# Per-layer embedding and its projection weights: from the FFN buffer into the weight ring

### What does this kernel compute?

```python
for i in range(DEPTH):
    h = rmsnorm(x, norm_mix_gain[i])
    z = h @ w_in[i]                       # 3072 columns: three mixers (RG-LRU, HGRN2, short conv)
    ...
    x = x + y @ w_out[i]
    x = x + conv_ffn(rmsnorm(x, norm_ffn_gain[i]), ffn_w_up[i], ffn_conv_w[i], ffn_w_down[i])
    gate = jax.nn.sigmoid((x @ ple_w_gate[i]).astype(jnp.float32))
    x = x + (gate * (p[i] @ ple_w_proj[i]).astype(jnp.float32)).astype(dt)
return rmsnorm(x, final_norm_gain)
```

### Which lines change?

The embedding tile becomes ring unit `G_PT`, the projection weights two ring units `G_PP(0)` and `G_PP(1)` of 512 output columns each. `PP` (and `PPL` in the last pass) reads them from their slots; the slot of the embedding and of the second half are free after the last projection step, that of the first half after the fourth. The stream has 119 units for a tile instead of 116. The semaphore and the two transfers outside of the ring are gone. All three lists of steps, and the orders of the input projections, are made anew; in them the `p` steps stand closer together.

```diff
-G_PP = 116
+G_PT = 116
+def G_PP(h): return 117 + h
...
-GN = [1024] * 76 + [768, 640, 768, 640] * 8 + [1024] * 8 + [2048]
+GN = [1024] * 76 + [768, 640, 768, 640] * 8 + [1024] * 8 + [0, 1024, 1024]
...
+    if kind in ("PP", "PPL"):
+        return [G_PT, G_PP(0)] if s == 0 else [G_PP(1)] if s == 4 else []
...
-    def wpp(t):
-        return a_buf[:, 16:20, :].rearrange("p j t -> p (j t)") if t < NTL - 1 else y6[:, 0:4, :].rearrange("p j t -> p (j t)")
-
-    def pT(t):
-        return a_buf[:, 20:22, :] if t < NTL - 1 else y6[:, 4:6, :]
...
-        return s_fg, FGI[t, "PG", g - 108]
+        if g < 116:
+            return s_fg, FGI[t, "PG", g - 108]
+        return s_fg, FGI[t, "PP", 3 if g == G_PP(0) else 7]
...
         def PP(t, n):
-            if n == 0:
-                e.wait_ge(s_pT, 32 * (t + 1))
-            wv = wpp(t).rearrange("p (k n) -> p k n", k=2)
+            pT = embedding(t, n == 0)
+            wv = projection(t, n // 4, n % 4 == 0)
             pst = take(FBANK[t, "PP", n], s_xp, 8 * t + n + 1)
             for k in range(2):
-                i_ = mm(pst[:], wv[:, k, 128 * n:128 * n + 128], pT(t)[:, k, :], k == 0, k == 1)
+                i_ = mm(pst[:], wv[:, k, 128 * (n % 4):128 * (n % 4) + 128], pT[:, k, :], k == 0, k == 1)
...
-            src = w_d[l][128 * GOFF[g]:128 * GOFF[g + 1]].rearrange("(p n) -> p n", p=128)
-            e.dma_start(out=wbf[sl][:, 0:n], in_=src).then_inc(s_wld[sl], 16)
+            if g == G_PT:
+                e.dma_start(out=wbf[sl][:, 0:1024].rearrange("p (k t) -> p k t", k=2),
+                            in_=p_d[l][:, tile_slice(t)].rearrange("(k p) t -> p k t", p=128)).then_inc(s_wld[sl], 16)
+            else:
+                src = w_d[l][128 * GOFF[g]:128 * GOFF[g + 1]].rearrange("(p n) -> p n", p=128)
+                e.dma_start(out=wbf[sl][:, 0:n], in_=src).then_inc(s_wld[sl], 16)
...
-            if g == (G_PG(PLE_AT) if t < NTL - 1 else G_UP(PLE_LAST, 0)):
-                if t < NTL - 1:
-                    e.wait_ge(s_fg, FGI[t, "D", KC - 1])
-                else:
-                    e.wait_ge(s_mg, MGI[t, "O", KC - 1])
-                e.dma_start(out=pT(t), in_=p_d[l][:, tile_slice(t)].rearrange(
-                    "(k p) t -> p k t", p=128)).then_inc(s_pT, 16)
-                e.dma_start(out=wpp(t), in_=w_d[l][128 * GOFF[G_PP]:128 * GOFF[G_PP + 1]].rearrange(
-                    "(p n) -> p n", p=128)).then_inc(s_pT, 16)
```

Of the lists, the last TensorE rows show the manner of it (the last mixer and output projection, then the second-last embedding, then the last FFN and embedding):

```diff
-SDDqtNzSDtDPtDDNSXzXDNhPDhDXDhrDDOOOOOOOOggpfppgpgggggppppUUUUUUUUUUUUUUUUUUUUUUDDzDDDDDDDDDDDDDDJLLJJJLJLJLJL
-JLJJLLJJLJLJLJLJLLZLZ
+DSDqzSNDttDPtDDNDSXPzhDXNXhDhDrDDOOOOOOOgOgfggggppppggppppUUUUUUUUUUUUUUUUUUUUUUDDzDDDDDDDDDDDDDDJLLJJJLJJLJJL
+LJJLLJJLJLJLLJLJLLZLZ
```

More of the change, by code:

```diff
@@ L28 @@
 NW = 12
-PLE_AT = 1
-PLE_LAST = 8
 X1_AT = 5
@@ L72 @@
 PE_SEQ = """
[L73 to L77, removed]
@@ L78 @@
-mDtDSDqNStDtPDDNXSXIIPDNDIhhDXIhDrDIOODIOIOOOOOIIggGgIgpGIfgIgGgppIpgpIpppIIUUUUUUUIUUUIUUUIUIUIIIIUUUUUUUDDDm
-DSDqDtDDttDNSIPNDIXSIDPNDXhDXhDIhDrDIOIIOIOgGgOOpOOOpggIGpgggIpgIpGfppIIIIUUUpIUUUUUIIUUUUIUUUIUUUUUUIUIIDIDDD
-SDDqtNzSDtDPtDDNSXzXDNhPDhDXDhrDDOOOOOOOOggpfppgpgggggppppUUUUUUUUUUUUUUUUUUUUUUDDzDDDDDDDDDDDDDDJLLJJJLJLJLJL
-JLJJLLJJLJLJLJLJLLZLZ
+mIIIIIIIIIIIGGGIIIIIIIIIIIIIStNmSqNtPtSINXPXhhIXIhIIrIIIOOOOOOOOGIGGIfIIIUUUUIUUUIUIUIIUUUUIUUUUIIIIIUUUUUDDDm
+DDSDDttNSDqtDPDDXIIhNSXIPNIDhDXDhDrDIOIOIIOOOOOIOIggGfgGIgIUggggUppGIppIIpIpIppIUUUUIUIIUUIUUUIUUIUUUUUUUUDDmD
@@ new lines @@
+DDStDDtNStDqNPDDSDPDNXDXXhDhIIhIDrDIIOOIOOIIOOIOOgGggGgfIgIIgGggIUUpppIpppIIppUUUIUUUUUIUIIIUUUIIUIUUUUUUUDDDD
+DSDqmtDtNSDPtDDNXSDXPDNIhXhIIDhIDrDDIOOIOOIOOOgOgIfgGgIIgGgggUUpIpGpppIpppIUIUUIUIIUUIIUUUUIIUIUIUIUUUUUUUDDDD
+DmSDtDtNtqSDPDNDSDPNDDXIXhIDXDhhDrIIIOOOOIOOgIIOOIIggggGIGfGgIIIggUpUppIppIpppUUIUUIUUUIUUIUIUUIUUIIUUUUUUDDDm
+DDSDDtqDtSNPNtDDXSXIINIPDDXhhDIhDrDIDIOIOOOOIOIOgOggGgGIIfggGggIppIpppIppIIUpUUUUUIIUIUUUUUUIUIUIIIUUUUUUUDDDm
+DDSDDqtDNSDNttPDIXIXISDhPDhNDXDhDrDIIOIIOOIOGgOggOgIOgOgGIgGIfIgIIUpUppppIppIIpUUUUUUIUUUUIUUIUUUIUUUUIUDIIDDD
@@ L93 @@
-lUlVIVleeeIIyyyyyyyyszkxxxxkxxyyybyyybykyhzhjjhwjrrrraHHHfHffHfHfHfHfpfpippppppUUVyVUUVVUUVUyVUVUyVUVUVUVVUUVV
-UyUVUyVUyVVUUVUVUyyVVzHHHHHHHHPPPYYPYPYPPYPYYPPYPYPPYYPPPZYYYYYZ
+mmmmmmmmnIIIdduddIIuIuIIIIdgggqIdllIaIIIeelIIIIIeqmmmImImmmmnkskxxxxkxxbbhIhjjIhjIwIrrrrIIuuffffuffgIggffiIUIU
+IVVUUIVUVUVUVIUIIVVUVUUVUVqUVUIIVIaUVUIVUVIqImVmmmUUIVmmUVmUIVmUlVVlenleekksxxxxkxxbbhIIjIhjhwIjrrrrHHIHufIfff
+HHHfuffHfIHIppgigpIpUppppuIUgIIIVUIVUVIUVIIUVdUVUVUIIVUVUVUVUIqVUIVqmmVmUUVIUVmUVUaVmmUVmUmVUlVVlenleekkksxxxx
@@ new lines @@
+xxbbhhjhjIIwIjrrrrHHIHIuHffufHfIHHHffIffpgppgpiuIpIpIppUgUIVIUVUVVUUVIVUUVUVIUIVVIUIVUIUqVUVIVUqImVmmmIUmUVaUm
+VUVIUVUVlUVVlleemmesnkkxxxxhkxxbbhIjhjIIwjIrrrrHIuHufHfIHfHHfHffHpffppgiIppgIpppUUuIgVIVUIUIVIUVIUVVUUVUIIIVUV
+UVUVIIVUqVUUqIVmVmUmmUVUIVIVUmmUVUmVmUalVVlelenekkksxxxxxxbbhhIjhIwjjrrHrrHHIHIHHIufffIHufHffpIIfppufpgpIggpiI
+ppUIUIVUVUVIUVUVUIVUIVUIVVUUVUIVVIUUqIVUVUVqImmmImUVVUUIVmmVUUVmmUVlVleenlaeskkxxxxxxbbkhhIIIhwjjIjrrrrHHHIfIu
+HHufHffHffHpIppgfpgfIuippgIppIIUUVUVUVIUIIVVUIUVVUUVUVUVUVIIUqVIUIVUVImmmVmUmmUqVVUmUVmUVUValUIVVenlIleeskxxkx
@@ L95 @@
+xxxkbbhIhIIjhwjjrrrrHHIHIHuHfHufHIfHpgpffpufppIgpfIfgpiIpUUIIIVIUVUVVUUVVUIUVUVUIIVUVUVUqVUVUVUVUVVUIUVVUIUIIV
+UlIVVlleeyyyyIyyeyqyszykkxxxxxxbkyybyyyyyhjzhahjjwrrrrHHHfffHfHfHHfHpffpippppppUUVVUUVyUVVUUyVUVUVUVyUVyUVUVUV
+yVUUVUVUVUVUVUyVUyVyVHzHHHHHHHPPPPPYPYPPYPYYPPYPYYPYYPPYYPZYYYYZ
 """
 DVE_SEQ = """
-AAAAhhhhhhhdhcccdvsdddgdddvsgkgipAAAkAkhhhhpyyhRhhhpRmnnnoaaavbbbcvcOOOcOBOBOOBOBffffffffsUUVUVUVVUUViUVUVUVUV
-UVUVVUUVVUUVsUAAAVVUVUVUVUAUVVggDkDghpkDkphhhDhyyRhhhpDmnRnnodDaaaDbbbcOcvOOcBOvOBOBDOsOsBPfffPPPfffffUPPUPPVU
@@ L99 @@
[L99 to L103, removed]
@@ L104 @@
-hkDyyhhhhhhpRmDpnnnDRoaaDaDbbbcOvcvODOcBOPOBOPOOPBPBPPPffffffffUUPVVUUiVVUUVUVUVUVUVsVUUVUVVUVUVUVUVUUVsVUUVUV
-VgggkDkkpDDyypzzzzzzzRzmDpnnDnRozDzaaazbbbzOOzBOOOBDDOBOOBPzPPPffffffffPPPPUUzVVUUVVUVUVUVUVUVUVUUVVUUzVVUVUVU
-UVVUVUUVUVVDzDzzzzDzzzDDDDDLLLLLLLLLLLLLLLLZZZZZZZZZZZZZZZZ
+AAAAhhhhhdhhhcccdddddddvsgvsgikgkkAApAAphhhhyhyhhhpRmRnnnoaavabbbccvcOOOOBOBOOOBBffffffffsUUVVUUVUVUVVUUVVUVUU
+VUVsUVUVVUiVUUVAAVUUVAVUVUUAVVgDgkgDpkkhpDhhhhDyyRhhhpmRDnnnoDaaDabbbcOcOBvOvOcBOOBOODBssffffffffUPPPPPPPPUVUV
@@ new lines @@
+UVdiVUUVUVVUVUUVUVUVUVUVVUAVUVUVAUVUAVUVUAUVVgDgkgDkpkDphhhDRyyhpDRhmhnhhnnoDaaDabbbcOvOcOBOvDBOOcOBOBsfffffff
+fUPPPPPPPPVUUVUVVUUVVUVUVUUVisUVVUVUUVUAAVVUVUAVUVUVUVUUVVgDggkApDkkhDyphhyRDDhhphhhRmnnDnoaaDabbbccOOOOvBBOOD
+BOcOBvffffffsffUPPPPPPPPUVUVUVUsVUVVUUVUVUVVUiUVVUUVUAVVUAUVUVVUAVUVUAUVVgDgkDgpkkhhpDhyDyRDhphhhhRmDnnnoDaaaD
+bbbOOcOOcBOcvOBOvsOBsBffffffffPUPPPPPPPUVUVUViVUVUVUUVUVVUUVUVUVUVVUVUAAUVVUUVVAUVUUAVVgDgkkDhghpkhhyypDhRhhhp
+mDnnRnDoDaaDavbbbcOcOcOOBBvOODsBOOBfffffPPPPPPfffPPUUVUVUiVUVUVUVUVUVVUUVUVUVUsVUAVAVUUVVAUVUVUAVUUVVgDkhggDph
@@ L107 @@
+kkDhypyhhhhhRmnDnpnDRoaDDaabbbcOvcOvBODOcOBOOBOBffffffffiPUPPPPPPPUVUVUVVUUVVUVUUsVUVVUVUVUVUVUVUUVVUUVVUVUUsV
+VgggDkkpkDpyDyzzzzzDzzRmpRznDnnoDzaaabbbOOODzzBOOBOzDBOzOBffffffffzPPPPPPPPUUzVVUUVUVVUVUVUVUVUVUVUzVUUVVUVUVU
+VUUVVUVUUVVDDzzzzzDzDzDDDDLLzLLLLLLLLLLLLLLZZZZZZZZZZZZZZZZ
 """
@@ L119 @@
 PE_IN = """
[L120 to L127, removed]
+abcvqsukmjwtlxfedghirpno
+mubawxvcstjldkferhqpogni
+buacvmwxtskheljidofqnprg
+acbmuwxvstjldkeigpqfhrno
+bcamvuwxtsnedlijrqhkfgpo
+avumbcwxstjlkfgeodqrpihn
+abucwmvxstjlkdfehpiorqgn
+uvabmwxcsjlkdfetqorpihgn
 """.split()
 ACT_IN = """
[L130 to L137, removed]
+abcsvqkmjultfdeghripno
+muabvcstdjlkferhqponig
+buacvmstkheljdiofqnpgr
+acbmuvstjldkegipfqhnor
+bcamvutsnledijqrhfkpgo
+vaumbcstjlfkgoedqrphni
+abucmvstjlkdfehopirgqn
+uvabmcsjlkfdetqoprihgn
 """.split()
@@ L316, in _build @@
     s_xin = [sem(f"x{i}_in") for i in range(NT)]
-    s_pT = sem("p_in")
     s_mg = sem("m_group")
@@ L612, in PG, with embedding, projection @@
             i_.then_inc(s_fg, 1)
+        def embedding(t, first):
+            w = weights(t, G_PT) if first else wbf[QI[t, G_PT] % NW]
+            return w[:, 0:1024].rearrange("p (k t) -> p k t", k=2)
+        def projection(t, h, first):
+            w = weights(t, G_PP(h)) if first else wbf[QI[t, G_PP(h)] % NW]
+            return w[:, 0:1024].rearrange("p (k n) -> p k n", k=2)
         def PP(t, n):
-            if n == 0:
-                e.wait_ge(s_pT, 32 * (t + 1))
-            wv = wpp(t).rearrange("p (k n) -> p k n", k=2)
+            pT = embedding(t, n == 0)
+            wv = projection(t, n // 4, n % 4 == 0)
             pst = take(FBANK[t, "PP", n], s_xp, 8 * t + n + 1)
             for k in range(2):
-                i_ = mm(pst[:], wv[:, k, 128 * n:128 * n + 128], pT(t)[:, k, :], k == 0, k == 1)
+                i_ = mm(pst[:], wv[:, k, 128 * (n % 4):128 * (n % 4) + 128], pT[:, k, :], k == 0, k == 1)
             i_.then_inc(s_fg, 1)
@@ L635, in PPL @@
             n, cols = i % KC, slice(HT * (i // KC), HT * (i // KC) + HT)
-            if i == 0:
-                e.wait_ge(s_pT, 32 * (t + 1))
-            wv = wpp(t).rearrange("p (k n) -> p k n", k=2)
```

(6 more changed lines are left out.)

### What does the profiler show before the change?

How to read it: one execution, slowest core, us unless ns; L and a number is a source line. 1 busy time by engine, 2 the same in 40 slices (tenths; PEclk the granted TensorE clock), 3 DMA queues, 4 the chain that set the end, 5 groups by cost and what they waited for, 6 DMA issues and landing times.

```text
span 1661.7 us, 29299 instructions; the slowest of 8 cores (1657.6 to 1661.7 us)
## 1 busy us (share of the span) xinstructions
PE 1605.6 (97%) x9032; PEld 761.1 (46%) x9032; DVE 1317.2 (79%) x2319; ACT 1113.7 (67%) x2094; POOL 504.3 (30%) x950
## 2 busy tenths in 40 slices
PE   5879999999999999999999999999999999989996
PEld 2444444444444444444444444444444444534444
DVE  4696899678985889877897789958898589978955
ACT  3858785667865776667866588566685576955734
POOL 3112333323332233323333233332333233332330
PEclk9889999999999999999999999999999999999999
DMA  9979999999999999999999999999999999999995
GB/s 166 178 125 139 153 125 182 162 159 152 125 143 162 149 145 128 148 163 152 134 133 156 156 152 131 135 157 155 152 128 137 162 151 146 145 169 164 165 173 112
DMA packets 147859, 248.09 MB, mean 149 GB/s; under 512 B 16000, under 2 KB 53504, under 8 KB 147712
## 3 DMA queue, kind: packets, MB, share of 16 engines
q0 software_dynamic: 137248, 229.04, 95.7%
q1 hardware_dynamic: 10464, 17.18, 3.9%
HBM read 466.76 MB, written 8.39 MB: 286 GB/s over the span
## 4 chain that ended last, share of the span: by engine, by line
PE 90%; DMA 4%; ACT 3%; DVE 2%; issue 1%; SPq 0%; POOL 0%; DVEq 0%; ACTq 0%; POOLq 0%
PE ps_accF L419 43%; PE ps_accM L419 26%; PE ps_po L419 21%; DMA sb_wbf<-w 2%; DMA sb_a_buf<-w 1%; ACT L672 1%; DMA sb_x_res<-x 0%; ACT sb_hyF L676 0%; DVE sb_rU L962 0%; DVE sb_x_res L962 0%; DVE sb_hyF L962 0%; ACT sb_rA L676 0%; ACT sb_hyM L676 0%; ACT sb_rI L676 0%; ACT sb_gg L676 0%
## 5 line engine op out<-in xcount | busy, mean ns | idle before, releaser
L1252 POOL DMA_DIRECT2D sb_wbf<-w x928 | 493.2, 533 | 1110.4 <-PE ps_accF L419 541.6
L962 DVE SCALAR_TENSOR_TENSOR sb_fbuf<-sb_fbuf,sb_par 128x512 bf16<-128x512 bf16 x704 | 481.6, 746 | 56.0 <-ACT sb_fbuf L676 55.9
L419 PE MATMUL ps_accF<-sb_a_buf,sb_wbf 128*128 128x512 bf16 x1856 | 420.9, 379 | 2.1 <-DMA sb_wbf<-w 2.0
L419 PE MATMUL ps_accF<-sb_hyF,sb_wbf 128*128 128x512 bf16 (+1 forms) x1536 | 335.3, 370 | 3.3 <-ACT sb_a_buf L676 1.4
L419 PE MATMUL ps_po<-sb_hyF,sb_wbf 128*128 128x512 bf16 x1408 | 318.3, 379 | 0.0
L419 PE MATMUL ps_accM<-sb_hyM,sb_wbf 128*128 128x512 bf16 x1280 | 299.2, 382 | 4.7 <-DVE sb_hyM L962 2.6
L419 PEld LDWEIGHTS ps_accF<-sb_a_buf,sb_wbf 128*128 128x128 bf16 x1856 | 177.6, 98 | 215.6 <-issue 11.2
L419 PEld LDWEIGHTS ps_accF<-sb_hyF,sb_wbf 128*128 128x128 bf16 x1536 | 149.4, 98 | 173.4 <-issue 8.6
L419 PEld LDWEIGHTS ps_po<-sb_hyF,sb_wbf 128*128 128x128 bf16 x1408 | 137.5, 98 | 165.7 <-issue 1.5
L419 PEld LDWEIGHTS ps_accM<-sb_hyM,sb_wbf 128*128 128x128 bf16 x1280 | 124.5, 98 | 155.9 <-issue 12.7
L676 ACT ACTIVATE sb_fbuf<-sb_fbuf 128x512 bf16<-128x512 bf16 x176 | 109.7, 628 | 52.2 <-DVE sb_fbuf L962 51.3
(11 more groups left out here) (175 smaller groups left out, 1714.3 us busy)
## 6 DMA issues: line engine op xcount, KB each, us to landing
sb_wbf<-w POOLq DMA_DIRECT2D x672, 256.0 KB, 6.5
sb_wbf<-w POOLq DMA_DIRECT2D x128, 192.0 KB, 5.1
sb_wbf<-w POOLq DMA_DIRECT2D x128, 160.0 KB, 5.0
sb_x_res<-x SPq DMA_DIRECT2D x3, 2048.0 KB, 19.9
out<-sb_x_res SPq DMA_DIRECT2D x24, 256.0 KB, 10.2
sb_a_buf<-w POOLq DMA_DIRECT2D x7, 512.0 KB, 12.8
sb_x_res<-x SPq DMA_DIRECT2D x8, 256.0 KB, 7.2
out<-sb_x_res SPq DMA_DIRECT2D x16, 128.0 KB, 2.0
```

The lines of the kernel that those rows point to most:

```text
L419: return e.matmul(out, lhsT, rhs, start=start, stop=stop, skip_group_check=skip)
L962: return e.scalar_tensor_tensor(out=out, in0=in0, scalar=scalar, in1=in1, op0=op0, op1=op1)
L1252: e.dma_start(out=wbf[sl][:, 0:n], in_=src).then_inc(s_wld[sl], 16)
```

### How long did it take before?

| what | before |
|---|---|
| time, median of 3 runs | 1665.83 us (1664.48 to 1665.87) |
| profiled execution, its time | 1662.7 us |
| its span on the slowest core | 1661.7 us |
| TensorE busy | 1605.6 us (97%) |
| VectorE busy | 1317.2 us (79%) |
| ScalarE busy | 1113.7 us (67%) |
| weights and embedding by the GpSimd queue | 229.04 MB |
| mean DMA rate | 149 GB/s |

### What happened to the run time?

New time over old: 1.0069, so slower.

The changed kernel is slower: 1.0069 times the kernel before, with a 95% interval of 1.0053 to 1.0085, which is 11.5 us on 1664 us. The profiled execution took 1674.18 us, its slowest core 1673.1 us.

What follows compares the result with a forecast made beforehand. TensorE was taken to bound the kernel. Sum: 1665.8 - 4 (removed wait) + 1 (last pass's bytes) + 0.5 (held slots) - 1 (new orders) = about 1662.3 us, 8 times in 10 between 1655 and 1669.

Steps and rivals of the forecast that it cites:

- the new orders as a gain of 1 us: First tile's mixer: remade step orders recover 1 us of the 16.7 us TensorE idle there.
- The held ring slots, counted as 0.5 us: Every tile: three units hold slots until the last projection step, shortening lookahead; closer steps limit the loss to 0.5 us.
- The removed wait, counted as 4 us: Last layer's second-last PLE: units issued about twelve ahead, without waiting for the last down-projection, save most of 4.2 us.
- The last pass's 768 KB, counted as a net loss of 1 us out of 5.6: End: 5.6 us of supply moves behind the down-projections, but the D stage is relieved as much; net loss 1 us.
- way to the other side: Held embedding slots starve ring half a microsecond per tile, last gate weights land 5.6 us later: 1670 us; slower 0.17.

### Why was the prediction wrong?

The forecast was 1662.3 us, between 1655 and 1669. The changed kernel took 1674.18 and 1676.82 us.

**Main cause: the new lists of steps.** With the new lists alone, and the embedding and its weights back in the FFN buffer, the kernel took 1672.1 us (one execution), against a median of 1664.3 us for the kernel before: about 8 of the 11.5 us. By the time of the last instruction, averaged over four cores, it is 9.3 of 10.6 us; the other 1.3 us are the net of what the place in the ring costs and gives, told below. The step that failed is the one that took the new orders as a gain of 1 us, out of the idle time in the first tile. The prediction had itself said that TensorE was busy for 204.76 of 205 us in the middle, so that a new order could only lose there, and then put no loss into the sum. With the lists alone the kernel was 3.9 us behind at the up steps of pass 5 and 6.1 us at the last output projection. The first tile gave nothing: in the changed kernel its idle fell by 1.9 us between 42 and 125 us, and yet its up steps ended 0.5 us later.

**How the lists lose it.** TensorE waits for short moments on mixer tiles: 2.2 us for the evicted keys and 1.1 us for the masked scores in the middle of the run, on a core where the kernel before waited 0.8 us in all. They don't come from the ring, for they are the same to 0.1 us with and without it. Putting the new order of the down-projection and mixer stages alone into the old lists, in six of the seven stages, gave 1666.7 and 1667.1 us against 1661.4 to 1663.8 us for the kernel before, about 4 us slower, with the same kind of waits (1.6 us for the keys, 1.1 for the masked scores, and 1.1 for `sb_au`, an input of another mixer). The rest of the lists' cost is not isolated by a run: the trace puts 1.8 us into the last pass's up steps and 2.3 us into the tail, on the kernel with the new lists alone. Taking the new mixer stages out of the new lists gave no gain in total, as a new wait of 3.0 us appeared at one of the joints; up to there only 0.8 us had come back. Which of the three engines' lists it is was not tested either.

**The held ring slots, counted as 0.5 us.** The mechanism was right and the size too small. The embedding's slot is kept from the first to the last projection step, no unit behind the next eleven can be issued, and in the embedding of pass 4 one core fetched next to nothing for about 11 us (0 to 3 GB/s in seven slices of 1.6 us). The ring had enough lead for TensorE to lose little of it: on the new lists the place in the ring costs 2.3 us by the up steps of pass 5.

**The removed wait, counted as 4 us.** The wait went, but it was worth less, and not for the reason given. The 4.2 us were those of the slowest core; on the four cores that I compare it was 1.6 to 3.7 us, and between the last output projection and the end of the embedding of pass 6 the changed kernel gained 2.5 us. The prediction said that as ring units the embedding goes out with no wait for the last down-projection. It does wait: a unit goes out when the one twelve places before it has been read, and with the old lists that is the last weight of the down-projection, with the new ones even a weight of the output projection behind it. With the old lists and only pass 6 in the ring, one core issued it at 1472.3 us, after the last down step, where the kernel before issued it at 1471.9. That kernel gained 2.5 us in the same stretch, and most of it comes from the halved weights: the first 256 KB landed at 1487.1 us, where all 512 KB had landed at 1488.9. With the new lists and no ring the wait for the embedding was gone as well, as the projection comes four gate steps later there (on one core about 24 us after the issue of its weights, not 17), but 1.4 to 2.5 us of waits for ring weights stood in its place, and the gain was 0.8 us. And on the old lists the gain was given back at once: with only pass 6 in the ring the kernel was 1.0031 times the one before, since the up steps of the last pass then lost 7.8 us. The held slots had let no unit go out for 15.6 us, and a unit that stood behind the early load of 768 KB took 24.12 us from issue to landing, where it had taken 18.3 us.

**The last pass's 768 KB, counted as a net loss of 1 us out of 5.6.** It depends on the lists. On the old ones, with the last pass alone in the ring, everything was within 0.8 us until the last down step, and at the end the kernel was 5.5 us behind: the size named in the prediction's way to the other side. On the new lists the tail lost 3.8 us against the kernel with everything in the old place (39.4 against 35.6 us from the last down step to the end), and 3.3 us had been gained before it, mostly in the up steps, where no early load stood before the weights. There the net is 0.5 us. With the last pass alone put back into the old place, the changed kernel's lists otherwise, it is 0.8 us. So my 1 us was near for the new lists only, and the prediction had no reason by which it could have told the two apart; whether TensorE's lateness is what does it was not tested.

So the way to the other side that I named, slots that starve the ring and last weights that land late, was there, with 2.3 us in the middle on the new lists and 5.5 us at the end on the old ones. It was not the main cause, and I had named no rival for the lists in the middle at all.

### What carries over to other kernels?

When the bounding engine is busy for all but 0.2 us of 205, a remade order has only a downside in that stretch, and it needs a term of its own in the sum: here about 8 us, much of it in waits of 0.2 to 1.1 us. A unit in a prefetch ring that is read over a long stretch holds up every unit behind it, though each of them is small; put long-lived data into a buffer of its own (reading it in one go may do as well; no run here tested it). Where weights are used about as fast as they arrive, removing a wait pays only if the ring's lead is kept. And when two kernels are compared step by step, compare at points where both have done the same work, and count from the first such point, since two executions can be 1.8 us apart there.

### What did the runs show of the hardware that I had not expected?

- The DMA queues of a core could stand at 0 to 3 GB/s for about 11 us, in a stretch where TensorE takes 256 KB in each 1.73 us, and TensorE's waits for ring weights in the 95 us from 1140 us on were 0 to 2.0 us, depending on the core.
- A 256 KB unit issued behind 768 KB on the same queue took 18.3 us to land in the kernel before, where the median of such units is 6.5 us, and 24.12 us after a burst of twelve. In the changed kernel that median was 9.9 us, with the same 248.09 MB moved.
- Among the 8 cores of one execution of the changed kernel the spans differ by 10 us (1663.1 to 1673.1), and in the kernel before by 4 us (1657.6 to 1661.7), at mean granted clocks of 0.988 to 0.992. TensorE's waits for ring weights were 13.2 us on the changed kernel's slowest core and 6.0 us on core 0 (1664.2 us), and the slowest core sets the time.
